# Experts' down product turned round: tokens as the stationary side, 512 weight columns streamed, two left-over tokens on VectorE

**Profiler page.** How to read it: one execution, slowest core, us unless ns; L and a number is a source line. 1 busy time by engine, 2 the same in 40 slices (tenths; PEclk the granted TensorE clock), 3 DMA queues, 4 the chain that set the end, 5 groups by cost and what they waited for, 6 DMA issues and landing times.

```text
span 2497.8 us, 54520 instructions
## 1 busy us (share of the span) xinstructions
PE 2420.6 (97%) x20353; PEld 2400.7 (96%) x20353; DVE 1322.5 (53%) x1773; ACT 1211.7 (49%) x1798; POOL 683.8 (27%) x857
## 2 busy tenths in 40 slices
PE   7948999999999999999999999999999999999997
PEld 7937999999999999999999999999999999999997
DVE  5666545455454545555454545545454545545475
ACT  5753444444444444444444444444544444444464
POOL 0003223150413224051423314051422315041101
PEclk9978999999999999999999999999999999999998
DMA  7734666576666666666666566666666657666794
GB/s 235 216 116 137 197 190 185 187 199 202 185 203 183 185 202 185 202 186 201 185 201 186 185 193 194 202 185 202 185 195 191 185 187 200 202 185 202 227 322 175
DMA packets 436285, 486.03 MB, mean 195 GB/s; under 512 B 21257, under 2 KB 416257, under 8 KB 436258
## 3 DMA queue, kind: packets, MB, share of 16 engines
q1 hardware_dynamic: 410530, 433.82, 55.4%
q0 software_dynamic: 21120, 35.08, 6.1%
q10 hardware_dynamic: 4608, 16.78, 1.7%
HBM read 443.26 MB, written 42.50 MB: 194 GB/s over the span
## 4 chain that ended last, share of the span: by engine, by line
PE 91%; DVE 1%; ACT 1%; issue 0%; POOL 0%; DVEq 0%; ACTq 0%; POOLq 0%
PE bank L1300 89%; PE bank L1305 2%; ACT marks_a L791 0%; DVE key_t L1079 0%; DVE y_rows L1292 0%; DVE marks_v L1053 0%; DVE w_lo L1192 0%; DVE flag L1060 0%; DVE x_lo L1197 0%; ACT junk L874 0%; POOL out L695 0%; DVE cand L1066 0%; DVE tile_cum L1108 0%; DVEq L162 0%; DVE rank L1112 0%
## 5 line engine op out<-in xcount | busy, mean ns | idle before, releaser
L1192 DVE TENSOR_TENSOR w_lo<-raw,w_hi 128x1024 fp32r<-128x1024 f32 x768 | 940.2, 1224 | 551.8 <-ACT w_hi L812 540.2
L1300 PE MATMUL bank<-x_hi,w_hi 128*128 128x258 f32 x4096 | 1161.7, 284 | 5.4 <-issue 3.4
L1300 PE MATMUL bank<-x_lo,w_hi 128*128 128x258 f32 x4096 | 1164.5, 284 | 0.0
L1300 PE MATMUL bank<-x_hi,w_lo 128*128 128x258 f32 x4096 | 1146.9, 280 | 0.0
L812 ACT ACTIVATE w_hi<-raw 128x1024 fp32r<-128x1024 f32 x765 | 804.9, 1052 | 243.7 <-PE bank L1300 208.6
L1300 PEld LDWEIGHTS bank<-x_hi,w_hi 128*128 128x128 f32 x4096 | 778.4, 190 | 9.8 <-issue 9.8
L1300 PEld LDWEIGHTS bank<-x_hi,w_lo 128*128 128x128 f32 x4096 | 783.4, 191 | 0.0
L1300 PEld LDWEIGHTS bank<-x_lo,w_hi 128*128 128x128 f32 x4096 | 777.9, 190 | 0.0
L1300 PE MATMUL bank<-hid_hi,w_hi 128*128 128x258 f32 x2048 | 584.8, 286 | 0.0
L1300 PE MATMUL bank<-hid_lo,w_hi 128*128 128x258 f32 x2048 | 581.7, 284 | 0.0
L1300 PE MATMUL bank<-hid_hi,w_lo 128*128 128x258 f32 x2048 | 574.7, 281 | 0.0
(11 more groups left out here) (180 smaller groups left out, 1150.7 us busy)
## 6 DMA issues: line engine op xcount, KB each, us to landing
raw<-in_moe_w_gate SPq DMA_DIRECT2D x128, 1024.0 KB
raw<-in_moe_w_up SPq DMA_DIRECT2D x128, 1024.0 KB, 5.7
raw<-in_moe_w_down SPq DMA_DIRECT2D x128, 1024.0 KB, 4.9
h_in<-in_x SPq DMA_DIRECT2D x18, 512.0 KB, 5.6
x_rows<-h_acc ACTq DMA_DIRECT2D x16, 512.0 KB, 5.9
out<-x_rows ACTq DMA_DIRECT2D x16, 512.0 KB, 5.1
h_acc<-h_mid SPq DMA_DIRECT2D x17, 448.0 KB, 4.8
u_rows<-u_out SPq DMA_DIRECT2D x17, 448.0 KB, 3.0
```

What stands on the lines that cost most here:

```text
L1192: nc.vector.tensor_tensor(w_lo[:, a % 4], quarter_view(a // 2 % 4, a % 2), w_hi[:, a % 4].bitcast(f32), ALU.subtract).then_inc(split_lo, 1)
L1300: return nc.tensor.matmul(dst, lhs, rhs, start=start, stop=stop)
```

**Old kernel.**

| | before |
|---|---|
| time, median of 3 | 2501.06 us |
| the profiled execution's own time | 2500.26 us |
| its span | 2497.8 us |
| TensorE busy | 2420.6 us (97%) |
| VectorE busy | 1322.5 us (53%) |
| ScalarE busy | 1211.7 us (49%) |
| GpSimd busy | 683.8 us (27%) |
| mean busy share of the DMA engines over 400 to 2000 us | 0.63 to 0.64 |
| granted TensorE clock over 400 to 2000 us | 1.00 |
| chain that ended last | PE 91% of the span, 89% of it at the matmul line L1300 |

**Computes.**

```python
def _expert_choice_ffn(u, router_w, w_gate, w_up, w_down):
    ...
    g, idx = lax.top_k(jnp.swapaxes(aff, 1, 2), cap)
    ...
    hid = jax.nn.silu(jnp.einsum('becd,edf->becf', xs, w_gate)) * \
        jnp.einsum('becd,edf->becf', xs, w_up)
    ys = jnp.einsum('becf,efd->becd', hid, w_down) * g[..., None].astype(u.dtype)
    out = jax.vmap(lambda yb, ib: jnp.zeros((T, D), u.dtype).at[ib].add(yb))(
        ys.reshape(B, N_EXPERTS * cap, D), flat_idx)
    return out
```

**Change tried.** In the first 15 experts the down product takes one 128-row block of hidden rows at a time: 128 tokens are stationary, 512 output columns of the weights are streamed, and four banks (4 to 7) collect over all 16 blocks. The two left-over tokens of an expert are done on VectorE, as 32 multiply-adds of 128x1024 into `acc_left`, and summed over the partitions by four matmuls with ones into four groups of 32 partitions of bank 4 (`fold_left`), after the first 8 quarters of the next expert. The 17 transposes of the result go away, ScalarE's scaled copies move to the start of the next expert, and the small result passes through a DMA and a product on GpSimd. The ring has 8 slots (6 in the last expert); the down pieces are whole rows. GpSimd sends the next list 8 quarters later. The last expert's down product stays as it was.

```diff
-        raw = sb("raw", [P, 4, 8 * 256], f32)
+        raw = sb("raw", [P, LAST_SLOTS, 8 * 256], f32)
...
+            def down_rows(e, m):
+                i, s = m - 16, slot_of(m)
+                sp.dma_start(raw_slot(s).rearrange("p (h d) -> p h d", h=2),
+                             down_rows_v[:, ds(KF * e + 2 * i, 2), :]).then_inc(loaded_w[s], 16)
...
+            with sp.Fori(0, NE - 1) as n:
+                for m in range(SLOTS, 24):
+                    sp.wait_ge(split_lo, QE * n + 2 * (m - SLOTS) + 2)
...
+                for m in range(SLOTS):
+                    k = 2 * m + 1
+                    if k in SPLIT_LATER:
+                        sp.wait_ge(split_lo, QE * n + 32 + k + 1)
+                    else:
+                        sp.wait_ge(left_done, 32 * n + 2 * k + 2)
+                    gate_up_piece(n + 1, m)
...
-                    pool.wait_ge(quarters, QE * n + c + 2)
+                    pool.wait_ge(quarters, QE * n + c + 10)
...
+            def rows_out(n):
+                act.wait_ge(scattered, 48 * n)
+                act.wait_ge(list_kept, 3 * n + 3)
+                act.wait_ge(quarters, QE * n + QE)
+                for f in range(4):
+                    b_, half = f // 2, f % 2
+                    nc.scalar.activation(y_rows[:, b_, half * 512:half * 512 + 512], bank[:, 4 + f, :], ACT.Copy,
+                                         scale=gates_now[:, b_:b_ + 1]).then_inc(y_rows_done, 1)
...
+            def add_left(n, step_):
+                j = LEFT_STEPS.get(step_)
...
+                if k == 0:
+                    dve.wait_ge(folded, n)
+                    nc.vector.tensor_scalar(acc_left[:, t], down_row_view(k), by, None, ALU.mult)\
+                      .then_inc(left_done, 1)
+                else:
+                    dve.wait_ge(left_done, 32 * n + j - 1)
+                    nc.vector.scalar_tensor_tensor(out=acc_left[:, t], in0=down_row_view(k), scalar=by,
+                                                   in1=acc_left[:, t], op0=ALU.mult, op1=ALU.add)\
+                      .then_inc(left_done, 1)
...
+        LEFT_STEPS = {20: 0, 21: 1, 22: 2, 23: 3, 24: 4, 25: 5, 26: 6, 28: 7, 29: 8, 30: 9,
+                      **{32 + i: 10 + i for i in range(16)},
+                      48: 26, 49: 27, 50: 28, 52: 29, 53: 30, 54: 31}
...
+            def down_row(n, k):
+                pe.wait_ge(split_lo, QE * n + 32 + k + 1)
...
+                s = k % 4
+                for b in range(2):
+                    toks = slice(b * P, b * P + P)
+                    terms = ((hid_hi, w_hi), (hid_hi, w_lo), (hid_lo, w_hi))
+                    for i, (h, w) in enumerate(terms):
+                        for half in range(2):
+                            last = mm(bank[:, 4 + 2 * b + half, :], h[:, k, toks],
+                                      w[:, s, 4 * half:4 * half + 4].rearrange("p m j -> p (m j)"),
+                                      k == 0 and i == 0, k == KF - 1 and i == 2)
+                last.then_inc(quarters, 1)
+
+            def fold_left(n):
+                pe.wait_ge(left_done, 32 * n + 32)
+                pe.wait_ge(y_rows_done, 4 * n + 4)
+                for half in range(2):
+                    for t in range(LEFT):
+                        j = half * LEFT + t
+                        last = mm(bank[j * QUAD:(j + 1) * QUAD, 4, :], ones[:, 0:QUAD],
+                                  acc_left[:, t, half * 512:half * 512 + 512], True, True)
+                last.then_inc(folded, 1)
...
+            gate_up(0, 0)
             with pe.Fori(0, NE - 1) as n:
-                with pe.Fori(0, 4) as b:
+                with pe.Fori(1, 4) as b:
                     gate_up(n, b)
-                for q in range(16):
-                    down_quarter(n, q)
+                for k in range(KF):
+                    down_row(n, k)
...
                 pe.wait_ge(x_lo_done, XT * n + 2 * XT)
-                for f in range(4):
-                    turn_y(n, f % 2, f // 2, 4 + f)
-                pe.wait_ge(y_rows_done, 5 * n + 1)
-                pe.wait_ge(y_left_done, n + 1)
-                turn_block(bank[0:SMALL_ROWS, 4, 0:P], y_left[:].rearrange("p m t -> p (m t)"))\
-                    .then_inc(y_turned, 1)
+                gate_up(n + 1, 0)
+                fold_left(n)
```

More of the change, by code:

```diff
@@ L55 @@
 SMALL_ROWS = KD * LEFT
+SLOTS = 8
+LAST_SLOTS = 6
 ROW = 272
@@ L270, in encoder_kernel @@
         hid = sb("hid", [P, 2, CAP], f32)
-        x_rows = sb("x_rows", [P, 3, D], f32)
+        y_rows = sb("y_rows", [P, 2, D], f32)
+        x_rows = sb("x_rows", [P, 2, D], f32)
+        hid_left = sb("hid_left", [P, KF, LEFT], f32)
+        all_but_last = ExitStack()
+        acc_left = sb("acc_left", [P, LEFT, D], f32, all_but_last)
+        y_quad = sb("y_quad", [P, 512], f32, all_but_last)
+        y_four = sb("y_four", [2 * LEFT, 512], f32, all_but_last)
+        y_small = sb("y_small", [2 * LEFT, 512], f32, all_but_last)
+        raw_more = sb("raw_more", [P, SLOTS - LAST_SLOTS, 8 * 256], f32, all_but_last)
+        all_but_last.close()
+        x_more = sb("x_more", [P, D], f32)
+        junk = sb("junk", [P, D], f32)
+        y_more = sb("y_more", [P, D], f32)
         y_t = sb("y_t", [P, KD, CAP], f32)
-        y_rows = sb("y_rows", [P, 3, D], f32)
-        y_left = sb("y_left", [P, KD, LEFT], f32)
-        y_small = sb("y_small", [SMALL_ROWS, P], f32)
         h_rows = sb("h_rows", [P, 3, D], f32)
-        junk = sb("junk", [P, D], f32)
+        fin_rows = [x_rows[:, 0], x_rows[:, 1], x_more[:]]
+        last_rows = [y_rows[:, 0], y_rows[:, 1], y_more[:]]
         half_ss = sb("half_ss", [P, 2, 3], f32)
@@ L295, in quarter_view, with slot_of, raw_slot, down_row_view @@
             return raw[:, s, :].rearrange("p (k f) -> p k f", k=8)[:, :, half * P:(half + 1) * P]
+        def slot_of(piece, last=False):
+            return piece % SLOTS if not last or piece < SLOTS else (piece - SLOTS) % LAST_SLOTS
+        def raw_slot(s):
+            return raw[:, s] if s < LAST_SLOTS else raw_more[:, s - LAST_SLOTS]
+        def down_row_view(k):
+            return raw_slot(slot_of(16 + k // 2))[:, k % 2 * D:(k % 2 + 1) * D]
+        def split_view(idx, last=False):
+            if idx >= 32 and not last:
+                return down_row_view(idx - 32).rearrange("p (k f) -> p k f", k=8)
+            piece = raw_slot(slot_of(idx // 2, last)).rearrange("p (k f) -> p k f", k=8)
+            return piece[:, :, idx % 2 * P:(idx % 2 + 1) * P]
+        def loads_of(n, piece, last=False):
+            turn_ = piece // SLOTS if not last or piece < SLOTS else 1 + (piece - SLOTS) // LAST_SLOTS
+            return 16 * (24 // SLOTS) * n + 16 * (turn_ + 1)
         def many_keys(i, c0, c1):
@@ L327, in encoder_kernel @@
         stored_u = [sem(f"stored_u{s}") for s in range(2)]
-        loaded_w = [sem(f"loaded_w{s}") for s in range(4)]
+        loaded_w = [sem(f"loaded_w{s}") for s in range(SLOTS)]
         weights_scaled = sem("weights_scaled")
@@ L400, in encoder_kernel @@
         y_turned = sem("y_turned")
-        y_left_done = sem("y_left_done")
+        hid_left_done = sem("hid_left_done")
+        left_done = sem("left_done")
+        folded = sem("folded")
+        quad_done = sem("quad_done")
+        quad_packed = sem("quad_packed")
+        small_done = sem("small_done")
         y_rows_done = sem("y_rows_done")
@@ L509, in _, with load_piece @@
                     tile_out(FIRST - 1 + r, j, load_tile)
-            def load_piece(view, e, c, s, down=False):
-                src = view[e, :, :, c * 256:(c + 1) * 256] if not down else view
-                sp.dma_start(raw[:, s, :].rearrange("p (k f) -> p k f", k=8), src).then_inc(loaded_w[s], 16)
+            def load_piece(view, e, c, s):
+                sp.dma_start(raw_slot(s).rearrange("p (k f) -> p k f", k=8),
+                             view[e, :, :, c * 256:(c + 1) * 256]).then_inc(loaded_w[s], 16)
             for i in range(FIRST - 1 + BODY * TURNS, NT):
@@ L532, in expert_pieces @@
[L532 to L541, removed]
@@ L543, in _ @@
-            with sp.Fori(0, NE - 1) as n:
-                expert_pieces(n)
-                gate_up_pieces(n + 1, 0, QE * n + QE - 6)
-            expert_pieces(NE - 1)
+            for m in range(4, SLOTS):
+                if m == LAST_SLOTS:
+                    for s in range(2):
+                        sp.wait_ge(stored_h[s], 16 * ((NT + 1 - s) // 2))
+                        sp.wait_ge(stored_u[s], 16 * ((NT + 1 - s) // 2))
+                    sp.wait_ge(part_routed, NT)
+                load_piece((gate_v, up_v)[m % 2], 0, m // 2, m)
@@ new lines, in _, with gate_up_piece @@
+            down_rows_v = moe_w_down[0].rearrange("e (k p) d -> p (e k) d", p=P)
+            def gate_up_piece(e, m, last=False):
+                view, c, s = (gate_v, up_v)[m % 2], m // 2, slot_of(m, last)
+                sp.dma_start(raw_slot(s).rearrange("p (k f) -> p k f", k=8),
```

(123 more changed lines are left out.)

160 lines of the change are left out of this document (84 added, 76 removed).

**Estimate beforehand.** TensorE was taken to bound the expert phase. From 2501 us, 41 us for the down products and 5 us at the experts' ends were subtracted and 5 us for stalls added: 2460 us, between 2425 and 2492.

**Effect.** About level: a run takes 0.47% less time than it did.

| | before | after |
|---|---|---|
| time, median | 2500.19 us (4 runs) | 2488.47 us (4 runs, 2488.12 to 2489.51) |
| ratio, 95% interval | | 0.9953 (0.9941 to 0.9965) |
| span of the profiled execution | 2497.8 us | 2486.4 us |
| VectorE busy | 1322.5 us (53%) | 1862.7 us (75%) |
| from turning the first expert's left-over tokens to turning the last one's | 2116.7 us | 2091.2 us |

The account below looks back on a forecast made before the run.

Parts of the forecast that it names:

- That TensorE sets the time: Expert phase: TensorE is busy throughout, and VectorE and ScalarE wait for it.
- If the extra stays per instruction: Down product: about 0.0125 us comes with each instruction, so a 512-column matmul takes 0.226 us and the product 43.4 us.
- the 41: Down product: 2.7 us saved in each of 15 experts, 41 us, with 192 matmuls of 512 columns.
- strongest way to slower: Extra grows with columns (0.2385 us a matmul), fold matmuls run one after another; about 2530 us; chance of slower 0.11.
- the sum: Whole kernel: 2501 us, less 41 and 5 us, plus 5 us for stalls, gives 2460 us.
- The end of an expert, 0.4 us less: Expert's end: 2.26 us of turning back goes, fold and wait come; 0.4 us saved, 5 us in all.
- The forecast wait of 0.5 us: At the fold: TensorE waits 0.5 us for the last multiply-add, at the end of VectorE's seventh step.
- 1.4 us forecast: Fold: four float32 matmuls of 512 columns, 32-wide groups overlapping, take about 1.4 us.
- That VectorE would be tight and keep up: VectorE: 114 us of about 139 an expert; 2.5 us a step against TensorE's 2.7; splits three steps ahead absorb it.
- the 5 us allowed for stalls: Whole kernel: 5 us added in all for stalls.

**Why the prediction was right in direction and too large by 29 us.**

The kernel became 11.7 us faster; 41 us less were forecast. The main cause of what was measured is a gain of 27 us over the first 15 experts, 1.8 us each in TensorE's own stream (1.2 us in the down product, 0.6 us at its end), of which some 15 us were lost again to one stop in the last expert.

- **That TensorE sets the time** was right, before and after. In the 15 experts it waits for nothing but the last multiply-add, 0.48 us each time.
- **"If the extra stays per instruction" was the main step that failed.** The forecast took the 0.0125 us that a 258-column matmul needs beyond its columns at 2.4 GHz for a cost of each instruction, and so expected 0.226 us for a 512-column one. It takes 0.2333 us, an extra of 0.020 us. So the down product takes some 1.2 us less instead of 2.7 (46.1 against 44.8 us by the two paces; 1.2 us by the 1.8 us an expert less the 0.6 us at its end), and 23 us of the 41 never were. With the 512-column matmuls cut in two of 256, and the loop kept short, each takes 0.1185 us and the kernel 2499.14 us against 2488.05 us: two streams of 256 cost 0.237 us, one of 512 costs 0.2333 us, so only some 0.004 us comes with an instruction and the rest with the columns, as far as these two lengths tell. The prediction's strongest way to slower named just this (0.2385 us a matmul); the truth lay nearer to it than to the sum. The profile before has fp32r matmuls of 256 and 258 columns only, which can't tell the two readings apart, and the sum should have held both. The Trainium skill (TensorE: Matmul & The Clock Gate, section "Back-to-back issue gap") gives N / 2.4 + 2.5 ns for the isolated gap of a matmul at the full clock, about 216 ns at 512 columns; the traces here have 233 ns in a stream of fp32r matmuls, and the measurement decides.
- **The weight load is the smaller part of it.** With 64 instead of 128 tokens stationary, and the record of a weight load 134 instead of 188 ns, a 512-column matmul takes 0.231 us and the kernel 2480.84 us in one run; and twice the loads, in the streams of 256 columns, cost only the 0.004 us. How the larger part arises stays open.
- **The end of an expert, 0.4 us less**, was about right: 2.26 us of transposes before, 1.64 us for the fold after, 0.6 us less. The forecast wait of 0.5 us is there (0.48 us). The four fold matmuls, 32 columns wide each, overlapped and take 1.16 us beside it, or 1.09 us where nothing waits, against 1.4 us forecast.
- **That VectorE would be tight and keep up** was right. Its busy time rose from 53% to 75%, and in the 15 experts TensorE never waits for a split. With the multiply-adds cut to 8 columns the kernel took 2479.9 us, 8.6 us less, nearly all of it at the fold (0.55 us an expert), and the matmuls kept their 0.2333 us.
- **What the sum left out, without a reason,** is the last expert, the second step that failed. The left-over tokens' result now leaves TensorE eight quarters later and goes through a DMA (6.8 us), GpSimd (1.0 us) and a scatter (6.0 us), and ScalarE had an old wait for exactly that, ahead of its weight splits. TensorE waited 12.8 us and lost about 1.8 us more at half clock. With this wait and the final normalisation moved eight quarters back the kernel took 2478.92 us, 9.6 us less; 128 more matmuls ran in 27 us, and some of it was given back by a wait of 2.1 us and a tail 1.7 us longer. The diff named the wait's semaphore (`scattered`), and the scatter could have been priced from the trace before.

The terms: 23 us for the pace and 12.8 + 1.8 us for the stop were too hopeful, 37.6 us. Against them stand the 5 us allowed for stalls in the experts, which weren't needed, and some 4 us more than forecast at the ends of the experts (0.6 us 15 times, against 5 us). That leaves 28.6 us of a miss of 29.3 us (41 against 11.7). The long streams are worth about what the kernel won: with two of 256 columns each it was as slow as before (ratio 0.9992, 0.9982 to 1.0001).

**What to carry to other kernels.**

When only one matmul length is in the trace, its extra over the full clock may go with the instruction or with the columns: work the sum out both ways. Half as many matmuls, twice as long, gained only 1.5% of the pace here (0.2333 us against 0.237), where an extra per instruction would have given 5% (0.226 us against 0.238). When a result leaves one engine later, look for everything that waits for it once at the end of a loop: an engine that works in program order stops all its other work at such a wait. And one stop can cost more than half of fifteen equal gains of 1.8 us, so the last turn needs a sum of its own.

**What the runs showed of the hardware.**

A loop body of 768 matmuls with their weight loads cost TensorE a stop of some 4.6 us at each turn, with 2.38 MB through the instruction queue; bodies of 384 and 576 had none, and 0.26 to 0.29 MB. The 768-matmul kernel took 2592.84 us, and the same matmuls with a body of 576 took 2499.14 us. The Trainium skill (Runtime: NRT & Kernel Launch, section "Instruction fetch mechanics") says that a taken branch whose target is outside the pages held forces a DMA fetch before the engine can go on. The trace with the long body agrees: a stop at each turn, and 2.09 MB more of instructions. The bodies of 384 and 576 matmuls branch back at least as often, without a stop and without those bytes; where between 576 and 768 the stops begin, no run tells.

In the stop of 11.4 us the granted clock fell to 0.5 after about 5 us without matmuls and stayed there for 4 us of the work that followed (0.51 from 2354.5 to 2358.5 us). With the long loop body it fell within a stop of 4.58 us, and the 4.2 us of work behind it ran at 0.51; a wait of 2.1 us, in the kernel with the final tiles moved, left it at 1.00. So a stop can cost TensorE more than its length, but a good part of the slow stretch can pass while it still stands: 10.24 us of it in the first case, only 4 us of them with matmuls.
